# Last pieces of a stage by token tile, and the next stage opened with one tile's products

## The chip, the cores and the metric

The kernel runs on one core of a Trainium2 chip. The metric is device time in microseconds: the median of the runs shown before the change is 951.96 us (three runs, 951.92 to 952.75). The profile is of one execution that took 952.5 us itself; its span, from the first to the last recorded instruction, is 950.5 us. TensorE's clock has two levels, 1.2 and 2.4 GHz; the profile gives the granted clock as a share of the higher one.

## The reference

256 tokens of width 1024 run through two blocks in float32. The first block has two attention layers (differential attention, then stick-breaking attention with shared keys and values). The second block has two layers, each of a mixer and a convolutional feed-forward network, each with a norm ahead and a norm behind:

```python
for layer in range(DEPTH):
    u = rms_norm(x, norm_gains[layer, 0])
    mix = ab_mixer(u, ...) if layer % 2 == 0 else hgrn2_mixer(u, ...)
    x = x + rms_norm(mix, norm_gains[layer, 1])
    u = rms_norm(x, norm_gains[layer, 2])
    ff = conv_ffn(u, ffn_w_up[layer], ffn_conv_w[layer], ffn_conv_b[layer], ffn_w_down[layer])
    x = x + rms_norm(ff, norm_gains[layer, 3])

def conv_ffn(u, w_up, conv_w, conv_b, w_down):
    hdn = causal_dwconv(u @ w_up, conv_w) + conv_b
    gate, val = jnp.split(hdn, 2, axis=-1)
    return (jax.nn.silu(gate) * val) @ w_down
```

`rms_norm(x, g)` is `x * rsqrt(mean(x*x) + 1e-6) * g`. The up weight is 1024 x 5632, the down weight 2816 x 1024.

## The kernel before

**Weights.** All weights are read as 288 pieces of 128x1024 float32, in the order of their use. SP's queue loads them into four raw buffers. ScalarE copies a piece into a high part (`act_hi`, L372; type fp32r, which TensorE multiplies at full rate) and VectorE subtracts that from the raw piece for the low part (`dve_lo`, L381). There are four buffers for such split pieces (`SPLIT`). `pe_take` waits for a high part, `pe_lo` for a low part; a piece's last product marks it `used`, and only then may ScalarE overwrite the buffer. A raw buffer may be loaded again when its low part is made. An activation is split the same way, in high and low features. A product is the sum high*high, high*low and low*high: the low activation is left out against the low weight. `mm` (L399) issues products, `tr` (L408) transposes.

**Stages.** A, B (the first block), AB (mixer 0), FFN0, C (mixer 1), FFN1. Each engine has its own program, written out by hand (`pe_ffn`, `act_ffn`, `dve_ffn` and so on). An engine works through its program in order, and waits stand at the instructions that need another engine's mark. So the order of the lines is the order of the queue.

**The end of a mixer.** The mixer's output has two token tiles (t = 0, 1: 128 tokens each) and two column halves (c = 0, 1), each in a PSUM bank of 128x512. Eight output pieces come in the order `A_OUT`. The last two are taken tile by tile (`pe_last_quarters`, L491). Behind them ScalarE squares the output and makes 1/rms (`act_mix_square`, `act_mix_end`), VectorE multiplies by the gain (`dve_mix_gain`) and adds to the residual `x_res` (`dve_mix_end`, `dve_mix_join`).

**The start of an FFN.** TensorE turns `x_res` (16 transposes of 128x128) so that the columns of the model lie on the partitions. ScalarE copies the turned blocks with a gain into high features and VectorE makes the low ones (`u_both`), in 128x256 operations over both token tiles. The 1/rms of the new norm is not in the features: it multiplies the products as a row. That row is made by VectorE (`dve_rms_diag`, L569: identity times 1/rms, two tiles) and a float32 product with ones on TensorE (`pe_rms_row`); `dve_rms_row` copies it. While it waits for the first features, TensorE runs products of the identity with itself (`pe_idle`).

**Inside an FFN** there are 22 steps. up(j) is 16 products of 512 columns (high weights against high and low features together) and 16 of 256 columns (low weights). ScalarE and VectorE sum the halves, multiply by the 1/rms row (L3086, L3090), run the convolution, silu and the product into `hid`. down(j) is 12 products of 512 columns into four banks; it runs `FFN_LAG` = 4 steps behind. The last two down pieces are taken tile by tile (`pe_down_ends`).

**The start of C** has the same form: turns, fillers, features (`u_t`), and then quarters of a chunk: a quarter is one piece, 24 products of 256 columns. After four quarters VectorE scales the chunk with the row in two 128x512 operations (`dve_feature_rms`, L592) and clamps it (L3389); ScalarE's exponentials and logarithms, k, gates and the decayed q (L3439) follow, and from quarter 13 on `pe_c_level` needs them.

Of the kernel before, what the change touches and what calls it, by code (L numbers as in the profile page):

```python
# [127 lines left out]
FFN_LAG = 4  # L128
# [50 lines left out]
def weight_pieces(a):  # L179
# [49 lines left out]
    return np.stack([p.reshape(P, PIECE) for p in pieces])  # L229

# [40 lines left out]
def build(nc, a, out):  # L271
# [89 lines left out]
    n_pieces = a["pieces"].shape[0]  # L361

    def act_hi():
# [8 lines left out]
        act.q.activation(w_hi[i % SPLIT][:, :], raw[i % RAW][:, :], ACT.Copy).then_inc(act.done, act.mark("hi", i))  # L372

    def dve_lo():

        i = dve.turn
        dve.turn += 1
        if i >= n_pieces:
            return
        dve.wait_ge(act, "hi", i)  # L380
        dve.q.tensor_tensor(w_lo[i % SPLIT][:, :], raw[i % RAW][:, :], w_hi[i % SPLIT][:, :].bitcast(F32),  # L381
                            ALU.subtract).then_inc(dve.done, dve.mark("lo", i))

    def pe_take():

        i = pe.turn
        pe.turn += 1
        pe.wait_ge(act, "hi", i)
        return i, i % SPLIT
# [22 lines left out]

    def pe_idle(n):

        for _ in range(n):
            mm(psum[:, 0, 0:P], ident, ident)
# [60 lines left out]
    def token_products(n, i, t, src_t, bank):  # L477
        hi, lo = (view(w[n % SPLIT], 0, PK, NC) for w in (w_hi, w_lo))
# [11 lines left out]

    def pe_last_quarters(name, c, src_t, u, pair):  # L491

        n2, _ = pe_take()
        pe.wait_ge(dve, u, "lo", 2)
        token_products(n2, 2, 0, src_t, 2 * pair)
        n3, _ = pe_take()
        pe.wait_ge(dve, u, "lo", 3)
        token_products(n3, 3, 0, src_t, 2 * pair).then_inc(pe.done, pe.mark("half0", name, c))
        token_products(n2, 2, 1, src_t, 2 * pair + 1).then_inc(pe.done, pe.mark("used", n2))
        token_products(n3, 3, 1, src_t, 2 * pair + 1).then_inc(pe.done, pe.mark("used", n3))  # L500
        pe.also("half1", name, c)
# [65 lines left out]
    rms_diag, rms_row = view(rms_buf, 0, ST, P), view(rms_buf, S, S)  # L567

    def dve_rms_diag(name):  # L569
        for t in range(ST):  # L570
            dve.wait_ge(act, "rstd", name, t)
            last = dve.q.tensor_scalar(rms_diag[:, t, :], ident, norm_rstd[name][t], None, ALU.mult)
        last.then_inc(dve.done, dve.mark("rms_diag", name))
# [35 lines left out]
    def x_turned(k):  # L609
        return psum[:, 2, 0:S] if k == 1 else psum[:, 4 + k // 2, (k % 2) * S:(k % 2 + 1) * S]  # L610

# [90 lines left out]
    post_sums = {n: tiny(ST) for n in ("ab", "f0", "c", "f1")}  # L702
    post_rstd = {n: tiny(ST) for n in post_sums}
    ffn_sums = tiny(2, ST)
# [985 lines left out]
    def dve_b():  # L1690
        dve.q.wait_ge(in_const, 16)
        for c in range(4):
            for i in range(4):
# [4 lines left out]
                elif (c, i) == (0, 1):  # L1698
                    dve_rms_diag("nb")
# [884 lines left out]
    def pe_ab():  # L2584
# [82 lines left out]
        for n in range(3, 6):  # L2667
            pe_mix0(n)
        pe_last_quarters("mix0", 1, u2_t, "yab", 1)

    def act_ab():
# [108 lines left out]
        act_hi()  # L2780
        act_hi()
        act_mix_first(0, "yab")
        act_hi()
        act_mix_end(0, "ab")

    def dve_ab():
# [4 lines left out]
        dve_rms_diag("n00")  # L2791
# [98 lines left out]
        dve_lo()  # L2890
        dve_lo()
        dve_mix_first(0)
        dve_lo()
        dve_mix_end(0, "ab")
# [14 lines left out]
    mix_gained = view(scr, 4096, ST, D)  # L2909
    mix_sums, mix_part = tiny(2, ST), tiny(ST)  # L2910

    def act_mix_square(l, c, t):
        act.wait_ge(pe, f"half{t}", f"mix{l}", c)
        act.q.activation(normed[:, t, c * NC:(c + 1) * NC], psum[:, 2 * c + t, :], ACT.Square,
                         accum_out=mix_sums[:, c, t:t + 1]).then_inc(act.done, act.mark("mix_sq", l, c, t))

    def dve_mix_gain(l, c, t):
        cs = slice(c * NC, (c + 1) * NC)
        dve.wait_ge(pe, f"half{t}", f"mix{l}", c)
        dve.q.tensor_tensor(mix_gained[:, t, cs], psum[:, 2 * c + t, :], post_gain[:, cs], ALU.mult).then_inc(  # L2920
            dve.done, dve.mark("mix_gain", l, c, t))

    def act_mix_first(l, y):
        act.wait_ge(pe, "turned", y, 3)
        act_mix_square(l, 0, 0)
        act.wait_ge(dve, "mix_gain", l, 0, 1)
        act_mix_square(l, 0, 1)
        act.wait_ge(act, "mix_sq", l, 0, 1)
        act.q.activation(mix_part, mix_sums[:, 0, :], ACT.Identity, scale=1.0 / D, bias=eps1).then_inc(
            act.done, act.mark("mix_part", l))  # L2930

    def dve_mix_first(l):
        dve.q.wait_ge(in_post_gain, 16 * (2 * l + 1))
        dve_mix_gain(l, 0, 1)
        dve.wait_ge(act, "mix_sq", l, 0, 0)
        dve_mix_gain(l, 0, 0)

    def act_mix_end(l, name):
        rstd = post_rstd[name]
        act.wait_ge(act, "mix_part", l)  # L2940
        for t in range(ST):
            act_mix_square(l, 1, t)
            act.wait_ge(act, "mix_sq", l, 1, t)
            act.q.activation(rstd[:, t:t + 1], mix_sums[:, 1, t:t + 1], ACT.Ln, scale=1.0 / D,
                             bias=mix_part[:, t:t + 1]).then_inc(act.done, act.mark("ln", name, t))
            act.wait_ge(act, "ln", name, t)
            act.q.activation(rstd[:, t:t + 1], rstd[:, t:t + 1], ACT.Exp, scale=-0.5).then_inc(
                act.done, act.mark("rstd", name, t))
            if t == 0:
                act_hi()  # L2950

    def act_n2_square(l, name, t):
        norm = f"n{l}2"
        act.wait_ge(dve, name, "x0", t)
        act.wait_ge(dve, name, "x", t)
        act.q.activation(normed[:, t, :], x_res[:, t, :], ACT.Square, accum_out=norm_sums[norm][t]).then_inc(  # L2956
            act.done, act.mark("square", norm, t))
        act.wait_ge(act, "square", norm, t)
        act_rstd(norm_sums[norm][t], D, norm_rstd[norm][t], norm, t)

    def dve_mix_end(l, name):
        for t in range(ST):
            dve.wait_ge(act, "mix_sq", l, 1, t)
            dve_mix_gain(l, 1, t)
            dve.wait_ge(act, "rstd", name, t)
            if t == ST - 1:
                for kk in range(3):
                    dve_mix_join(l, name, kk)
                return
            for c in range(2):  # L2970
                cs = slice(c * NC, (c + 1) * NC)
                dve.wait_ge(dve, "mix_gain", l, c, t)
                dve.q.scalar_tensor_tensor(x_res[:, t, cs], mix_gained[:, t, cs], post_rstd[name][:, t:t + 1],
                                           x_res[:, t, cs], ALU.mult, ALU.add).then_inc(
                    dve.done, dve.mark(name, "x" if c else "x0", t))

    def dve_mix_join(l, name, kk):
        t, cs = ST - 1, slice(kk * S, (kk + 1) * S)
        dve.wait_ge(dve, "mix_gain", l, kk // 2, t)
        dve.q.scalar_tensor_tensor(x_res[:, t, cs], mix_gained[:, t, cs], post_rstd[name][:, t:t + 1],  # L2980
                                   x_res[:, t, cs], ALU.mult, ALU.add).then_inc(dve.done, dve.mark(name, "join", kk))
        if kk % 2:
            dve.also(name, "x" if kk == 3 else "x0", t)

    def pe_x_turn(norm, t, kk):
        for j in range(2):
            k = 2 * kk + j
            last = tr(x_turned(k)[:, t * P:(t + 1) * P], x_res[:, t, k * P:(k + 1) * P])
        if t == ST - 1:
            last.then_inc(pe.done, pe.mark("turned", norm, kk))  # L2990

    def pe_n2_features(l, name, free):

        for kk in range(KT // 2):
            pe.wait_ge(dve, name, "x" if kk // 2 else "x0", 0)
            for step in free(kk):
                pe.wait_ge(*step)
            if kk == 0:
                pe.wait_ge(dve, "mix_gain", l, 1, 0)
            pe_x_turn(f"n{l}2", 0, kk)  # L3000
        pe_idle(3)
        for kk in range(3):
            pe_n2_last(l, name, kk)

    def pe_n2_last(l, name, kk):
        pe.wait_ge(dve, name, "join", kk)
# [875 lines left out]
```

## Time and profile before

| what | before |
|---|---|
| median of three runs | 951.96 us |
| the profiled execution / its span | 952.5 / 950.5 us |
| TensorE busy | 941.1 us (99%) |
| VectorE busy | 756.8 us (80%) |
| ScalarE busy | 617.7 us (65%) |
| chain that ended last | PE 94%, DVE 3%, ACT 2%, DMA 1% |
| granted TensorE clock | 1.00 |
| weight piece, from issue to landing | 3.7 us (median) |

In the timeline each row has a start, the time until the last of its instructions ends, the engine, the line, the operation, output and inputs by the program's names, shapes, and a count. In brackets stand the idle time ahead of it on its engine and what ended that. Rows of several instructions are merged; the step from one instruction to the next is the row's time less the last one's own time, divided by the count less one. PE is TensorE, DVE VectorE, ACT ScalarE, POOL GpSimd, SP the queue that issues the loads. FFN0 begins near 431, C near 618 and FFN1 near 758.

### The profile page before, as it was taken

To read this page: it belongs to the slowest core of one execution; us is meant where nothing else is said; L and a number is where in the kernel's file an instruction comes from. 1 tells how busy PE (TensorE), PEld (TensorE's weight loads), DVE (VectorE), ACT (ScalarE), POOL (GpSimd) and SP (SyncE) were. 2 spreads that over 40 slices of the span, in tenths; PEclk is the share of its full clock that TensorE was granted. 3 is DMA by queue.
4 is the path that set the end of the run, shared out by engine and by line. 5 is a ranking of instruction groups with operands and counts; after the bars stand their busy time and mean duration, and the time that the engine had idled before them with its cause. 6 is when DMAs were issued, how large, how long until landed. Compare 5 with 4: busy or idle time off the path is not lost.

```text
span 950.5 us, 17080 instructions
## 1 busy us (share of the span) xinstructions
PE 941.1 (99%) x6966; PEld 815.5 (86%) x6966; DVE 756.8 (80%) x1210; ACT 617.7 (65%) x1015; POOL 15.5 (2%) x28
## 2 busy tenths in 40 slices
PE   9999999999999999999999999999999999999997
PEld 7877889988889987888888888899888888888886
DVE  5787678556867998778988888877876689888887
ACT  6666776447867765567766666677456577666665
POOL 0000000000000000000000000004000000000000
PEclk9999999999999999999999999999999999999999
DMA  8834555743354443354675666654545556666662
GB/s 297 260 116 142 146 175 144 220 150 112 93 173 120 149 129 117 90 177 138 180 220 186 187 197 187 190 184 149 157 131 160 155 158 196 200 197 186 194 199 89
DMA packets 44653, 158.05 MB, mean 166 GB/s; under 512 B 4896, under 2 KB 6432, under 8 KB 44576
## 3 DMA queue, kind: packets, MB, share of 16 engines
q1 hardware_dynamic: 43568, 154.29, 53.1%
q0 software_dynamic: 576, 2.10, 0.6%
q8 instruction: 54, 0.88, 0.4%
q10 hardware_dynamic: 432, 0.59, 0.3%
q14 instruction: 23, 0.19, 0.1%
HBM read 155.91 MB, written 1.05 MB: 165 GB/s over the span
## 4 chain that ended last, share of the span: by engine, by line
PE 94%; DVE 3%; ACT 2%; DMA 1%; issue 0%; ACTq 0%; DVEq 0%
PE psum L399 92%; PE psum L408 2%; DVE w_lo L381 1%; DMA raw<-in_pieces 1%; ACT scr L1056 0%; ACT u_both L630 0%; DVE scr L3282 0%; DVE x_res L3295 0%; DVE scr L1086 0%; ACT normed L2956 0%; DVE small L1067 0%; ACT u_both L615 0%; ACT normed L3266 0%; ACT u_hi L615 0%; ACT L920 0%
## 5 line engine op out<-in xcount | busy, mean ns | idle before, releaser
L381 DVE TENSOR_TENSOR w_lo<-raw,w_hi 128x1024 fp32r<-128x1024 f32 x287 | 345.6, 1219 | 50.1 <-ACT w_hi L372 49.5
L372 ACT ACTIVATE w_hi<-raw 128x1024 fp32r<-128x1024 f32 x287 | 296.3, 1052 | 42.7 <-PE psum L399 35.4
L399 PE MATMUL psum<-u_both,w_hi 128*128 128x512 f32 x704 | 168.9, 391 | 1.0 <-DVE u_both L621 0.8
L399 PE MATMUL psum<-w_hi,u_hi 128*128 128x512 f32 x400 | 161.5, 404 | 0.4 <-ACT w_hi L767 0.3
L399 PE MATMUL psum<-w_hi,u_lo 128*128 128x512 f32 x400 | 155.9, 391 | 0.0
L399 PEld LDWEIGHTS psum<-u_both,w_hi 128*128 128x128 f32 x704 | 131.1, 188 | 28.4 <-ACT u_both L615 1.2
L399 PE MATMUL psum<-w_lo,u_hi 128*128 128x512 f32 x400 | 123.6, 390 | 0.0
L399 PE MATMUL psum<-u_hi,w_hi 128*128 128x256 f32 x448 | 114.3, 288 | 0.3 <-DVE u_lo L621 0.3
L399 PE MATMUL psum<-u_lo,w_hi 128*128 128x256 f32 x448 | 112.1, 283 | 0.0
L399 PEld LDWEIGHTS psum<-u_both,w_lo 128*128 128x128 f32 x704 | 91.1, 191 | 4.0
L399 PE MATMUL psum<-u_both,w_lo 128*128 128x256 f32 x704 | 92.3, 283 | 0.0
L399 PEld LDWEIGHTS psum<-w_hi,u_hi 128*128 128x128 f32 x400 | 75.1, 188 | 17.8 <-issue 1.8
L399 PEld LDWEIGHTS psum<-w_lo,u_hi 128*128 128x128 f32 x400 | 75.0, 188 | 16.5 <-DVE w_lo L381 0.3
L399 PEld LDWEIGHTS psum<-w_hi,u_lo 128*128 128x128 f32 x400 | 75.3, 188 | 13.8
L399 PEld LDWEIGHTS psum<-u_hi,w_hi 128*128 128x128 f32 x448 | 85.7, 191 | 1.6 <-issue 0.6
L399 PEld LDWEIGHTS psum<-u_lo,w_hi 128*128 128x128 f32 x448 | 85.8, 192 | 0.1
L3081 ACT ACTIVATE scr<-psum 128x512 f32<-128x512 f32 x44 | 26.1, 593 | 90.0 <-PE psum L399 90.0
L3108 DVE SCALAR_TENSOR_TENSOR scr<-scr,cols 128x255 f32<-128x255 f32 (+1 forms) x176 | 73.5, 478 | 0.2
L399 PE MATMUL psum<-u_hi,w_lo 128*128 128x256 f32 x448 | 72.0, 283 | 0.0
L399 PE MATMUL psum<-w_hi,hid_lo 128*128 128x512 f32 x176 | 69.0, 392 | 0.0
L399 PE MATMUL psum<-w_hi,hid_hi 128*128 128x512 f32 x176 | 68.9, 392 | 0.0
L3098 ACT ACTIVATE scr<-scr,cols 128x256 f32<-128x256 f32 x88 | 48.2, 595 | 27.7 <-DVE scr L3090 27.7
(331 smaller groups left out, 1180.2 us busy)
## 6 DMA issues: line engine op xcount, KB each, us to landing
raw<-in_pieces SPq DMA_DIRECT2D x287, 512.0 KB, 3.7
post_gain<-in_norm_gains POOLq DMA_DIRECT2D x4, 512.0 KB, 4.6
x_res<-in_x SPq DMA_DIRECT2D x4, 256.0 KB, 5.7
const<-in_table SPq DMA_DIRECT2D x1, 928.0 KB, 6.3
out_x<-x_res SPq DMA_DIRECT2D x1, 512.0 KB, 2.6
cols<-in_cols SPq DMA_DIRECT2D x1, 384.0 KB, 5.8
raw<-in_pieces ACTq DMA_DIRECT2D x1, 256.0 KB, 5.0
raw<-in_pieces SPq DMA_DIRECT2D x1, 256.0 KB, 4.7
```

Of the source, the lines that this page charges most:

```text
L372: act.q.activation(w_hi[i % SPLIT][:, :], raw[i % RAW][:, :], ACT.Copy).then_inc(act.done, act.mark("hi", i))
L381: dve.q.tensor_tensor(w_lo[i % SPLIT][:, :], raw[i % RAW][:, :], w_hi[i % SPLIT][:, :].bitcast(F32), ALU.subtract).then_inc(dve.done, dve. ...
L399: return pe.q.matmul(o, lhs, rhs, start=start, stop=stop, **kw)
L408: return pe.q.transpose(o, src, ident[0:n, 0:n])
L3081: act.q.activation(up_sum[j % 2], psum[:, bank:bank + 2, 0:S], ACT.Copy).then_inc(act.done, act.mark("up", l, j))
L3098: last = act.q.activation(conv[j % 2][:, i, :], up_sum[j % 2][:, i, :], ACT.Identity, scale=col(f"tap2_{l}", j + i * FT), bias=col(f"bias_ ...
L3108: dve.q.scalar_tensor_tensor(conv[j % 2][:, i, back:], up_sum[j % 2][:, i, 0:S - back], col(f"tap{tap}_{l}", j + i * FT), conv[j % 2][:, i ...
```

## The change

Six things change.

1. `pe_mix_end` takes the last four output pieces of a mixer tile by tile: tile 0 of all four, then tile 1, with tile 0's turns between tile 1's products. Likewise `pe_down_ends` for the last four down pieces. `FFN_LAG` is 5.
2. `pe_ups_first` and `pe_c_first` open the next stage with tile 0's products with high weights of four pieces, in 256 columns (128 high, 128 low features), tile 1's turns between them, then tile 1's, then the low weights. The four pieces stay in the split buffers until then.
3. Features of these norms are made tile by tile, in 128x128 operations. The orders of ScalarE and VectorE are new; VectorE makes the low parts of the first four weight pieces behind the features of both tiles.
4. The first chunk of C has the sums of high and low features in two halves of a bank, and is brought out by a 128x1024 copy on ScalarE and a 128x1024 sum and product on VectorE.
5. At five norms (`nb`, `n00`, `n02`, `n10`, `n12`) the 1/rms row is two transposes of the broadcast 1/rms. `dve_rms_diag` goes.
6. `pe_idle` goes; the sum of the two partial squares behind a stage moves into ScalarE's logarithm as its bias (`act_out_part`, `act_out_rstd`). `u_both` lies in another buffer.

The core of the diff:

```diff
-FFN_LAG = 4
+FFN_LAG = 5
+LAST_DOWN = 4
...
+FFN_AT, C_AT = (116, 222), 182
...
+    def act_split(n):
+        while act.turn < n:
+            act_hi()
...
     def pe_rms_row(name, bank, *free):
-        pe.wait_ge(dve, "rms_diag", name)
         for step in free:
             pe.wait_ge(*step)
         for t in range(ST):
-            last = mm(psum[:, bank, t * P:(t + 1) * P], c_("ones"), rms_diag[:, t, :])
+            pe.wait_ge(act, "rstd", name, t)
+            last = tr(psum[:, bank, t * P:(t + 1) * P], norm_rstd[name][t].broadcast_to([P, P]))
         last.then_inc(pe.done, pe.mark("rms_row", name))
...
+    def pe_mix_end(l, src_t, u):
+        stage, norm, taken = f"mix{l}", f"n{l}2", []
+        for c, i in A_OUT[4:]:
+            n, _ = pe_take()
+            taken.append(n)
+            pe.wait_ge(dve, u, "lo", i)
+            last = token_products(n, i, 0, src_t, 2 * c)
+            if i == 3:
+                last.then_inc(pe.done, pe.mark("half0", stage, c))
+        for n, (c, i) in zip(taken, A_OUT[4:]):
+            if c:
+                for kk in range(2 * i - 4, 2 * i - 2):
+                    pe_tile_turn(norm, stage, 0, kk)
+            token_products(n, i, 1, src_t, 2 * c + 1).then_inc(pe.done, pe.mark("used", n))
+            if i == 3:
+                pe.also("half1", stage, c)
...
+    def act_mix_end(l, y):
+        stage, norm, at = f"mix{l}", f"n{l}2", FFN_AT[l]
         act.wait_ge(pe, "turned", y, 3)
+        act_out_square(stage, 0, 0)
+        act_out_part(stage, 0)
+        act_out_square(stage, 0, 1)
+        act_out_rstd(stage, 0)
+        act_split(at + 1)
+        act_out_square(stage, 1, 0)
+        act_out_part(stage, 1)
+        for kk in range(2):
+            act_tile_feature(norm, 0, kk, u_both)
+        act_split(at + 2)
+        for kk in range(2, 4):
+            act_tile_feature(norm, 0, kk, u_both)
+        act_out_square(stage, 1, 1)
+        act_out_rstd(stage, 1)
+        act_split(at + 4)
+        for kk in range(4):
+            act_tile_feature(norm, 1, kk, u_both)
+        act_rms(norm, stage)
+        act_split(at + 5)
...
+        dve_out_gain(stage, 0, 0)
+        dve_out_gain(stage, 0, 1)
+        dve_out_add(stage, 0)
+        dve_out_gain(stage, 1, 0)
+        for kk in range(4):
+            dve_tile_feature(norm, 0, kk, u_both)
+        dve_out_gain(stage, 1, 1)
+        dve_out_add(stage, 1)
+        for kk in range(4):
+            dve_tile_feature(norm, 1, kk, u_both)
+        dve_split(at + 4)
...
+    def pe_ups_first(l):
...
+        for j in range(2):
+            for part in range(2):
+                taken.append(pe_take()[0])
...
+                tile_high(j, part, 0)
+                if j:
+                    for kk in (2 * part, 2 * part + 1):
+                        pe_tile_turn(norm, stage, 1, kk)
         for part in range(2):
...
+            tile_high(0, part, 1)
+        lows(0)
+        for part in range(2):
+            tile_high(1, part, 1)
+        pe_rms_row(norm, 7, (dve, norm, "lo", 3))
+        lows(1)
...
+    def pe_c_first():
...
+        for i in range(4):
+            taken.append(pe_take()[0])
+            tile_high(i, 0)
+            if i >= 2:
+                for kk in (2 * i - 4, 2 * i - 3):
+                    pe_tile_turn(norm, "f0", 1, kk)
+        for i in range(4):
+            tile_high(i, 1)
+        for i, n in enumerate(taken):
+            if i == 2:
+                pe_rms_row(norm, 7, (dve, norm, "lo", 3))
...
+    def act_c_first():
+        act.wait_ge(pe, "first", "C")
+        act.q.activation(fe[:, 0:4, :], psum[:, 0:4, S:2 * S], ACT.Copy).then_inc(act.done, act.mark("C.first"))
+
+    def dve_c_first():
+        hs = heads_of(0)
+        dve.wait_ge(act, "C.first")
+        dve.q.tensor_tensor(fe[:, hs, :], psum[:, 0:4, 0:S], fe[:, hs, :], ALU.add).then_inc(
+            dve.done, dve.mark("ev", "C", 0))
...
+        dve.q.tensor_tensor(fe[:, hs, :], fe[:, hs, :], rms_row.unsqueeze(1).broadcast_to([P, 4, S]), ALU.mult).then_inc(
+            dve.done, dve.mark("C.first"))
...
     def act_c():
...
+        act_split(C_AT + 4)
+        for kk in range(4):
+            act_tile_feature("n10", 1, kk, u_c)
+        act_rms("n10", "f0")
+        act_split(C_AT + 6)
+        act_c_first()
```

## Rows read from the trace of the kernel before

**Rows 1.** The page, part 1: the engine, busy us, share of the span, instructions.
```profile
PE 941.1 (99%) x6966; PEld 815.5 (86%) x6966; DVE 756.8 (80%) x1210; ACT 617.7 (65%) x1015; POOL 15.5 (2%) x28
```
**Rows 2.** Timeline of TensorE from mixer 0 into FFN0.
```profile
419.93 0.39 PE L399 MATMUL psum<-w_hi,u_hi 128*128 128x512 f32 x1
...
432.06 0.83 PE L399 MATMUL psum<-first 128*128 128x128 f32 x6
...
434.48 1.26 PE L399 MATMUL psum<-u_both,w_hi 128*128 128x512 f32 x4 [0.38 <-DVE u_both L621]
...
440.89 0.71 PE L399 MATMUL psum<-rms_buf,const 128*128 128x128 f32 x4
441.36 3.90 PE L399 MATMUL psum<-u_both,w_hi 128*128 128x512 f32 x16
...
447.01 3.82 PE L399 MATMUL psum<-u_both,w_hi 128*128 128x512 f32 x16
450.66 2.08 PE L399 MATMUL psum<-u_both,w_lo 128*128 128x256 f32 x16
```
**Rows 3.** Timeline of ScalarE and VectorE, single operations in several places.
```profile
431.01 0.60 ACT L2914 ACTIVATE normed<-psum 128x512 f32<-128x512 f32 x1 [0.46 <-PE psum L399]
...
438.94 1.23 DVE L381 TENSOR_TENSOR w_lo<-raw,w_hi 128x1024 fp32r<-128x1024 f32 x1
...
624.15 2.30 ACT L630 ACTIVATE u_hi<-psum,cols 128x256 fp32r<-128x256 f32 x6 [1.28 <-PE psum L408]
...
625.02 2.44 DVE L641 SCALAR_TENSOR_TENSOR u_lo<-psum,cols,u_hi 128x256 fp32r<-128x256 f32 x6 [0.24 <-ACT u_hi L630]
...
323.49 2.14 ACT L2108 ACTIVATE scr<-psum,small 128x128 f32<-128x128 f32 x8
...
338.35 1.12 DVE L2187 TENSOR_SCALAR scr<-psum,scr 128x128 f32<-128x128 f32 x4
```
**Rows 4.** Timeline of all engines, the first steps of FFN0.
```profile
445.18 0.69 DVE L3090 TENSOR_TENSOR scr<-scr,rms_buf 128x512 f32<-128x512 f32 x1
...
449.75 0.68 DVE L3086 TENSOR_TENSOR scr<-psum,scr 128x512 f32<-128x512 f32 x1
...
458.14 3.82 PE L399 MATMUL psum<-u_both,w_hi 128*128 128x512 f32 x16
...
458.36 1.05 ACT L372 ACTIVATE w_hi<-raw 128x1024 fp32r<-128x1024 f32 x1
...
461.45 0.68 DVE L3086 TENSOR_TENSOR scr<-psum,scr 128x512 f32<-128x512 f32 x1
```
**Rows 5.** Timeline of TensorE from FFN0 into C.
```profile
617.98 0.39 PE L399 MATMUL psum<-w_lo,hid_hi 128*128 128x512 f32 x1
...
618.92 1.50 PE L399 MATMUL psum<-first 128*128 128x128 f32 x12
...
622.22 0.36 PE L399 MATMUL psum<-u_hi,w_hi 128*128 128x256 f32 x1 [0.28 <-DVE u_lo L621]
...
623.73 1.25 PE L408 MATMUL psum<-first,x_res 128*128 128x128 f32 x10
...
635.33 0.28 PE L399 MATMUL psum<-u_hi,w_hi 128*128 128x256 f32 x1
```
**Rows 6.** Timeline of VectorE and TensorE in C, from the first chunk to level 0.
```profile
637.58 0.69 DVE L3389 TENSOR_SCALAR scr<-scr 128x1024 f32<-128x1024 f32 x1
...
662.12 1.23 DVE L3439 TENSOR_TENSOR scr<-feat,scr 128x1024 f32<-128x1024 f32 x1 [1.13 <-ACT feat L3432]
...
664.77 0.19 PE L399 MATMUL psum<-scr,feat 128*32 128x16 f32 x1
```
**Rows 7.** Timeline of ScalarE, the end of the kernel.
```profile
946.43 0.29 ACT L540 ACTIVATE small<-small 128x1 f32<-128x1 f32 x1 [0.23 <-DVE small L3288]
```
**Rows 8.** Timeline of TensorE, the start of the kernel.
```profile
1.00 3.78 PE L399 MATMUL psum<-rms_buf 128*128 128x128 f32 x16 [1.00 <-POOL rms_buf L809]
...
5.47 0.72 PE L399 MATMUL psum<-rms_buf 128*128 128x128 f32 x5
```

More of the change, by code:

```diff
@@ L361, in build @@
     n_pieces = a["pieces"].shape[0]
+    slot = [i % SPLIT for i in range(n_pieces)]
     def act_hi():
@@ L566, in build @@
     rms_buf = sb("rms_buf", 2 * S)
[L567 to L573, printed above, removed]
+    rms_row = view(rms_buf, S, S)
     def pe_rms_row(name, bank, *free):
-        pe.wait_ge(dve, "rms_diag", name)
         for step in free:
@@ L610, in x_turned, with pe_x_turn @@
         return psum[:, 2, 0:S] if k == 1 else psum[:, 4 + k // 2, (k % 2) * S:(k % 2 + 1) * S]
+    def pe_x_turn(norm, t, kk):
+        for j in range(2):
+            k = 2 * kk + j
+            last = tr(x_turned(k)[:, t * P:(t + 1) * P], x_res[:, t, k * P:(k + 1) * P])
+        if t == ST - 1:
+            last.then_inc(pe.done, pe.mark("turned", norm, kk))
     def act_first_features(name, dst, gain):
@@ L2666, in pe_ab @@
         pe_yab(3)
-        for n in range(3, 6):
-            pe_mix0(n)
-        pe_last_quarters("mix0", 1, u2_t, "yab", 1)
+        pe_mix0(3)
+        pe_mix_end(0, u2_t, "yab")
     def act_ab():
@@ L2938, in act_mix_end @@
[L2938 to L3006, printed above, removed]
-        pe_x_turn(f"n{l}2", ST - 1, kk)
@@ new lines, in dve_out_add, with pe_tile_turn @@
+    def dve_out_add(stage, t):
+        dve.wait_ge(act, "rstd", stage, t)
+        for c in range(2):
+            cs = slice(c * NC, (c + 1) * NC)
+            dve.wait_ge(dve, "gain", stage, t, c)
+            dve.q.scalar_tensor_tensor(x_res[:, t, cs], gained[stage[:-1]][:, t, cs], post_rstd[stage][:, t:t + 1],
+                                       x_res[:, t, cs], ALU.mult, ALU.add).then_inc(
+                dve.done, dve.mark(stage, "x" if c else "x0", t))
+    def pe_tile_turn(norm, stage, t, kk):
+        pe.wait_ge(dve, stage, "x" if kk // 2 else "x0", t)
+        if t:
+            pe.wait_ge(dve, norm, "lo", 0, kk)
+        elif norm == "n10" and kk >= 2:
+            pe.wait_ge(dve, norm, "lo", 0, kk - 2)
+        for k in (2 * kk, 2 * kk + 1):
+            last = tr(tile_turned(norm, t, k), x_res[:, t, k * P:(k + 1) * P])
+        last.then_inc(pe.done, pe.mark("turned", norm, t, kk))
@@ L3180, in pe_down_ends @@
-        down_tile(n0, FT - 2, 1, 1).then_inc(pe.done, pe.mark("used", n0))
-        pe.also("down", l, FT - 2)
-        down_tile(n1, FT - 1, 1, 1).then_inc(pe.done, pe.mark("used", n1))
-        pe.also("down", l, FT - 1)
-        pe.also("ffn", l, 1, 1)
-    def pe_ffn(l, name, free):
-        norm = f"n{l}2"
-        pe_n2_features(l, name, free)
-        for j in range(FT + FFN_LAG - 2):
-            if j < FT:
-                if j:
-                    pe_up(l, j)
-                else:
-                    pe_up_first(l, j, name)
-            if j == 0:
-                pe_rms_row(norm, 7, (dve, norm, "lo", 3))
+        stage, ends, taken = f"f{l}", range(FT - LAST_DOWN, FT), {}
@@ new lines, in pe_down_ends @@
+        for j in ends:
+            n, _ = pe_take()
+            taken[j] = n
+            pe.wait_ge(dve, "hid", l, j)
+            for c in range(2):
+                down_hi(n, j, 0, c)
+                if c == 0:
+                    pe_lo(n)
+                last = down_lo(n, j, 0, c)
+                if j == FT - 1:
+                    last.then_inc(pe.done, pe.mark("half0", stage, c))
+        for j in ends[:-2]:
+            for c in range(2):
+                down_hi(taken[j], j, 1, c)
+                last = down_lo(taken[j], j, 1, c)
+            last.then_inc(pe.done, pe.mark("used", taken[j]))
+            pe.also("down", l, j)
@@ new lines, in pe_down_ends @@
+        for c in range(2):
+            if l == 0:
+                for kk in (2 * c, 2 * c + 1):
+                    pe_tile_turn("n10", stage, 0, kk)
+            for j in ends[-2:]:
+                down_hi(taken[j], j, 1, c)
+                last = down_lo(taken[j], j, 1, c)
+                if c:
+                    last.then_inc(pe.done, pe.mark("used", taken[j]))
+                    pe.also("down", l, j)
+                elif j == FT - 1:
+                    last.then_inc(pe.done, pe.mark("half1", stage, 0))
@@ L3197, in pe_ffn @@
+        pe.also("half1", stage, 1)
+    def pe_ffn(l):
+        pe_ups_first(l)
+        for j in range(2, FT + FFN_LAG - LAST_DOWN):
+            if j < FT:
+                pe_up(l, j)
             if j >= FFN_LAG:
@@ L3318, in dve_ffn_join @@
[L3318 to L3326 removed]
+        dve_out_gain(stage, 0, 0)
@@ L3328, in pool_ffn @@
+        dve_out_gain(stage, 0, 1)
+        dve_out_add(stage, 0)
+        if l == 0:
+            for kk in range(2):
+                dve_tile_feature("n10", 0, kk, u_c)
+        dve_out_gain(stage, 1, 0)
+        if l == 0:
+            for kk in range(2, 4):
+                dve_tile_feature("n10", 0, kk, u_c)
+        dve_out_gain(stage, 1, 1)
+        dve_out_add(stage, 1)
     def pool_ffn(l, x):
         pool_post_gain(l, 3, (dve, x, "x", 0), (dve, x, "x", 1))
-    N10 = [(u_t, gain_of("n10"))]
+    uc_t = (u_c[:, :, 0, :], u_c[:, :, 1, :])
@@ L3675, in pe_c @@
                     pe_feature("yc", normed, kk, [(dve, "C.y", 0)])
-        for n in range(6):
+        for n in range(4):
             pe_mix1(n)
@@ L3731, in act_c @@
                 act_feature("yc", 1, YC)
-        for n in range(7):
+        for n in range(5):
             act_hi()
@@ L3796, in dve_c @@
                 dve_feature("yc", 1, YC)
-        for n in range(7):
+        for n in range(5):
             dve_lo()
```

439 lines of the change are left out of this document (179 added, 260 removed).

## Prediction

> **What bounds the kernel now.** I read the page first: TensorE is busy 941.1 us of a span of 950.5 [rows 1], and the chain that ended last is nearly all TensorE. So the time is its instruction stream plus the gaps in it, and ScalarE and VectorE matter only where they make it late. Then I listed the products by their starts. Inside a stage a 512-column product follows the last after 0.227 us ((3.82-0.40)/15) and a 256-column one after 0.12 ((2.08-0.28)/15) [rows 2], without gaps. The gaps stand at the three places where one stage hands over to the next, and there the timeline of all engines says what ends last. From the start of tile 0 in the last four output pieces (419.93, called T below) to the start of up(2) (447.01) pass 27.08 us [rows 2]. The work in them is 48 products of 0.227, 16 turns of 0.109 and two up steps of 5.56 (both worked out below) and a 1/rms row of 0.47 (441.36-440.89), together 24.2. So 2.85 us are lost, 1.8 of them between 432.06 and 434.48, where six filler products and waits stand around six turns [rows 2]. The hand-over into FFN1 has the same order of work, and I count it the same.
>
> **The change, part by part, against the profiled time of 952.5.**
>
> *Unit prices.* A weight copy on ScalarE takes 1.05 us and its low half on VectorE 1.23; in a queue I count 0.95 and 1.13. A square takes 0.60 and 0.1 for its sum behind it; a 128x256 feature 0.365 on ScalarE ((2.30-0.48)/5) and 0.39 on VectorE. The change halves the features to 128x128 and doubles their number. No such feature is in the trace; the nearest rows with that shape from PSUM take 0.255 ((2.14-0.36)/7) and 0.26 ((1.12-0.34)/3) [rows 3, 4]. From below, half of the old price is 0.18; from above, the old price itself. I take 0.255 and 0.27: 16 halved ones then cost 4.1 us on ScalarE where 8 cost 2.9.
>
> *Into FFN0 and FFN1.* Products of two 128-column halves in place of one 512-column product: 64 x 0.12 for 32 x 0.227, +0.3 us. The row's transposes, 2 x 0.109, replace 0.47: -0.25. With no wait at all up(2) would start at T+24.3. I followed the queues as the new code orders them. TensorE: tile 0 of four pieces to T+5.4, then tile 1 with eight turns to T+11.8, tile 0's highs of up(0) to T+13.7, where it needs the third weight copy. ScalarE can begin tile 1's first square only at T+8.35; behind it stand the partial sum, four features, a copy, four features, the second square, ln and exp, and only then that copy: 0.7+0.3+1.0+0.95+1.0+0.7+0.45+1.05 = 6.1, so T+14.5. TensorE waits **0.8**. The turns of tile 1 follow at T+15.4 and T+16.8. VectorE has eight low features behind them, and the new order puts the low halves of the weights after all of these: the first one is done at T+20.25, where TensorE wants it at T+19.6: **0.66**. The features themselves cost 0.3 on the way and the second low half 0.2. Together 1.95 of stalls and some tenths of latency: up(2) starts at T+26.4, **0.7 earlier** than before.
>
> That is not kept. Before, VectorE ended the first product with the 1/rms row at 445.87, 1.14 us ahead of up(2); after, I get T+26.14, only 0.22 ahead. In the steps without a down product VectorE needs 5.85 us a step ((461.45-449.75)/2) where TensorE needs 5.56 ((458.14-447.01)/2), so it falls back 0.29 each time, and the weight copies of the second half follow it. At up(4) that copy ends at 459.41 and is needed 8 products after 458.14, at 459.96: 0.55 to spare [rows 4]. After: 0.55-0.92 = -0.37, and the longer lag adds one more step without a down product: **-0.66**. From the first down product on, TensorE's step is 2.7 longer and VectorE catches up, so it ends there. Net per FFN **-0.05**. The late low halves also hold back SP's transfers, since a raw buffer is free only behind its low half: the fifth piece can be fetched from T+20.3 and lands 3.7 later (the page's median), 2.4 ahead of up(2), so I add nothing; a slower landing is a cost I have not counted. The last four down steps by tile hold the same 48 products; by the same count the last low half is there when tile 0 wants it, with nothing to spare.
>
> *FFN0 into C.* The last product starts at 617.98 and the fourth quarter of C at 635.33. The last product's 0.23, 96 products of 0.12, 16 turns of 0.109 ((1.25-0.27)/9) and the row's 0.47 make 13.9 of these 17.35, so 3.4 are lost, 3.1 of them between 618.92 and 622.22 [rows 5]. In the new order tile 0 is finished under tile 1's products. I count two waits there, 0.28 for the features ahead of the last turns and 0.77 for the third weight copy, which ScalarE reaches behind its squares and features. With the shorter row, quarter 4 starts 3.4-1.05+0.25 = 2.6 earlier, bounded by 3.65 without waits. But the first chunk now comes in two halves of a bank: a 128x1024 copy on ScalarE, a 128x1024 sum and a 128x1024 product on VectorE (1.06+1.23+1.23) instead of two 128x512 operations of 1.28 together, and two more weight halves queue ahead of them. Its clamp, which ended at 638.27, comes 1.0 later though its products end 2.6 earlier. From it a chain of ScalarE and VectorE leads to q decayed (662.12 to 663.35), which the first level needs. TensorE reached that level at 664.77, with 1.4 to spare [rows 6]. So of 2.6 only 1.4-1.0 = **0.4** stay; the rest becomes a wait ahead of level 0 or at a late weight copy. If the chunk's chain were not later, it would be 1.4; if the chain were earlier with the products, up to 2.6.
>
> *The other 1/rms rows and the end.* Two more norms get the transposed row where TensorE has no gap: 2 x **-0.25**. VectorE also drops its scaled identities (0.28 each), which hide under its slack there. At the end the sum of the two partial squares leaves VectorE: ln starts after a wait of 0.23 for it [rows 7]. Some of that stays as ScalarE's wait for its own square, so between 0 and -0.23; I take **-0.14**. The filler products that go are in the losses above.
>
> Sum: -0.05 x 2 - 0.4 - 0.5 - 0.14 = **-1.15**, to 951.3. The median of the runs shown, 951.96, lies 0.5 below the profiled execution, so I predict **950.8**.
>
> *The clock.* The granted clock is 1.00 throughout. The first 16 products of the span, with TensorE idle before, follow each other after 0.225 us; the same form does it after 0.11 at 5.47 [rows 8], which are the lower and the higher level of 1.2 and 2.4 GHz. The change takes the fillers out and leaves waits of up to 0.8 us. By the sum the clock stays. The Trainium skill ("TensorE: Matmul & The Clock Gate", "Part 1: The HAM clock gate") says that throttled is the default and that activity releases the gate, so missing filler speaks against this change. No row of this kernel shows a fall after a wait of that length inside the work.
>
> **Rivals.**
>
> 1. *The hand-overs run close to TensorE's own rate.* If ScalarE and VectorE are done earlier than I count, because waits overlap better than a serial queue says, an FFN gains up to 2.8 and C 1.4, limited by the slack at level 0. All of it: 952.5-5.6-1.4-0.65 = 944.9, median 944.3; half of it about 947.6. For it: VectorE and ScalarE have gaps in these windows. Against it: each wait above is a sum of measured durations in one queue.
> 2. *Slower: the halved features.* If each costs what the old 128x256 one does, 16 of them are 1.8 us longer on ScalarE (16 x 0.11) and 1.9 on VectorE, and in an FFN the low halves behind them, hence up(2), come that much later; the step's surplus of VectorE hands it on. Each FFN +1 to +1.9, C +1: 953.4 to 955.5 as median. It decides from about 0.36 a feature. Against it: the shape's rows at 0.255 and 0.26.
> 3. *Slower: the clock falls at a hand-over.* The products behind it run at the lower level; 16 cost 1.8 us more there by the first row of the span, so about 2 us a place, 6 for three: 956.8. Against it: the wait of 0.38 ahead of 434.48 [rows 2] left the clock at 1.00.
> 4. *Nothing moves:* every stall merely changes its name. 951.9, inside the forecast's own range.
>
> **How the numbers follow.** What can be told from no change here is 0.2%, 1.9 us: 950.06 to 953.86. The forecast with rival 4 has 0.48 and its own range 949.4 to 952.4 (terms of 0.3 in each FFN, 0.5 in C); rival 1 has 0.34 between 944 and 949, rival 2 0.14, rival 3 0.04. Faster takes rival 1 and a part of the forecast's lower end, 0.40; slower most of rivals 2 and 3, 0.16; same 0.44. The range reaches from 946.6, past the half-way case of rival 1, to 954.8, most of rival 2.
>
> **What would show it.** The six, six and twenty filler products are gone and the granted clock stays 1.00 in every window. Up(2) starts about 26.4 us after tile 0 of the last four pieces, with a wait of 0.8 for ScalarE's weight copy and of 0.7 for VectorE's low half ahead of it; with rival 1 it starts below 25.5, with rival 2 above 27.3. The steps up(3) to up(5) show waits for a weight copy of 0.6 together. Quarter 4 of C starts 2.6 earlier against the end of the FFN, and level 0 only 0.4 earlier, with a new wait ahead of it. I am wrong in the mechanism if the waits in the hand-overs are for x_res or for the weights' transfers instead, or if level 0 moves with quarter 4.

## The result: 0.74% slower, and the profile after

The changed kernel takes 959.72 us (median of 4 runs, 958.75 to 959.98), the kernel before 952.36 beside it. The ratio is 1.0074, with a 95% interval of 1.0062 to 1.0086. I had predicted 950.8, in a range from 946.6 to 954.8: wrong, and on the wrong side. The span of the profiled execution is 957.98 us, 7.44 longer.

The page after: busy us, share and instructions; the granted clock in 40 slices; the chain that ended last.

```profile
PE 941.0 (98%) x6988; PEld 814.4 (85%) x6988; DVE 757.8 (79%) x1214; ACT 624.4 (65%) x1046; POOL 15.5 (2%) x28
...
PEclk9999999999999999999999999999999999999999
...
PE 86%; ACT 6%; DVE 5%; DMA 2%; issue 1%; ACTq 0%; SPq 0%
```

TensorE is busy as long as before [rows 1]; the 7.4 us are all waits, and the chain now runs 14% of the span over other engines, 6% before. The waits by engine and releaser, in us, times and longest:

```profile
PE psum L412 <- ACT w_hi L377: 5.7, 7, 1.0
PE psum L412 <- DVE scr L3114: 1.9, 2, 1.1
...
ACT w_hi L377 <- DMA raw<-in_pieces: 15.0, 11, 2.4
```

The last line is the one to look at. ScalarE waits 15.0 us for transfers of weight pieces, 9.3 of them in FFN0, C and FFN1. In the kernel before it was less than half, in five waits that all lie between 136 and 271 us, ahead of FFN0:

```profile
ACT w_hi L372 <- DMA raw<-in_pieces: 7.0, 5, 2.3
```

Timeline of TensorE after, the products that open each stretch and the waits in them:

```profile
419.53 0.39 PE L412 MATMUL psum<-w_hi,u_hi 128*128 128x512 f32 x1
...
434.13 1.23 PE L412 MATMUL psum<-u_both,w_hi 128*128 128x256 f32 x8 [0.71 <-ACT w_hi L377]
...
439.97 2.36 PE L412 MATMUL psum<-u_both,w_lo 128*128 128x256 f32 x16 [0.39 <-DVE w_lo L390]
...
447.46 2.09 PE L412 MATMUL psum<-u_both,w_hi 128*128 128x512 f32 x8 [1.08 <-DVE scr L3114]
450.50 2.11 PE L412 MATMUL psum<-u_both,w_hi 128*128 128x512 f32 x8 [0.95 <-ACT w_hi L377]
...
621.77 0.39 PE L412 MATMUL psum<-w_lo,hid_hi 128*128 128x512 f32 x1
...
635.50 1.12 PE L412 MATMUL psum<-u_c,w_hi 128*128 128x256 f32 x8
...
669.46 0.74 PE L412 MATMUL psum<-scr,feat 128*32 128x16 f32 x64 [0.50 <-DVE scr L3462]
...
751.91 0.39 PE L412 MATMUL psum<-w_hi,u_hi 128*128 128x512 f32 x1
...
779.58 0.47 PE L412 MATMUL psum<-u_both,w_hi 128*128 128x512 f32 x1 [0.82 <-DVE scr L3114]
...
952.68 0.39 PE L412 MATMUL psum<-w_lo,hid_hi 128*128 128x512 f32 x1
```

They answer to rows 2, 5 and 6; the second FFN's of the kernel before are these:

```profile
747.03 0.39 PE L399 MATMUL psum<-w_hi,u_hi 128*128 128x512 f32 x1
...
774.12 0.40 PE L399 MATMUL psum<-u_both,w_hi 128*128 128x512 f32 x1
...
945.09 0.39 PE L399 MATMUL psum<-w_lo,hid_hi 128*128 128x512 f32 x1
```

From such starts comes the table: how much longer a stretch is than in the kernel before. T0 and T1 are the first products of tile 0 in the last four pieces of the mixers. In the new order eight turns (0.87) stand ahead of FFN0's last product instead of behind it; they are moved to the stretch behind. The last two columns are two of the experiments below.

| stretch | predicted | changed | five raw buffers | four buffers, four edits |
|---|---|---|---|---|
| start to T0 (two 1/rms rows) | -0.50 | -0.40 | -0.47 | -0.79 |
| T0 to up(2) of FFN0 | -0.70 | +0.85 | -0.40 | -1.22 |
| up(2) to FFN0's last product | +0.66 | +2.47 | +1.38 | +1.15 |
| from there to level 0 of C | -0.40 | +1.77 | -0.45 | -2.60 |
| level 0 to T1 | 0 | +0.19 | +0.04 | -0.19 |
| T1 to up(2) of FFN1 | -0.70 | +0.58 | -0.39 | -1.23 |
| up(2) to the last product | +0.66 | +2.13 | +1.04 | +0.83 |
| last product to the end | -0.14 | -0.15 | -0.14 | -0.15 |
| sum | -1.12 | +7.44 | +0.61 | -4.20 |

The two openings of the FFNs, the steps behind them and C are where the prediction fails. What happens there is on ScalarE and VectorE. ScalarE at the start of FFN0:

```profile
443.62 1.06 ACT L377 ACTIVATE w_hi<-raw 128x1024 fp32r<-128x1024 f32 x1 [2.28 <-DMA raw<-in_pieces]
444.70 1.28 ACT L3238 ACT_TABLE_LOAD   x1
445.99 0.60 ACT L3109 ACTIVATE scr<-psum 128x512 f32<-128x512 f32 x1
...
449.41 1.04 ACT L377 ACTIVATE w_hi<-raw 128x1024 fp32r<-128x1024 f32 x1
```

VectorE in the same stretch, and SP's queue:

```profile
438.70 4.62 DVE L390 TENSOR_TENSOR w_lo<-raw,w_hi 128x1024 fp32r<-128x1024 f32 x4
446.62 0.69 DVE L3114 TENSOR_TENSOR scr<-psum,scr 128x512 f32<-128x512 f32 x1 [3.30 <-ACT scr L3109]
...
439.99 9.92 SPq L827 DMA_DIRECT2D raw<-in_pieces  x5
```

Read it from VectorE's first line. The low half of the first of the four pieces ends at 439.92, because it stands behind all features. Only then may its raw buffer be loaded with the fifth piece: SP issues that transfer at 439.99. It lands 3.6 us later, and ScalarE, whose next instruction is the copy of this piece, waits 2.28 us and copies it at 443.62. Behind this copy stand a table load of ScalarE and the copy that brings up(0) out of PSUM (445.99). VectorE waits 3.30 for that, adds the halves at 446.62, and only this frees the banks that up(2) needs: TensorE waits at 447.46. The convolution of up(0) follows as late, and the next weight copy (449.41) behind it: TensorE waits again at 450.50.

In C the same happens with the fifth to eighth piece. ScalarE there, then VectorE:

```profile
634.27 1.06 ACT L377 ACTIVATE w_hi<-raw 128x1024 fp32r<-128x1024 f32 x1 [2.34 <-DMA raw<-in_pieces]
636.21 1.06 ACT L377 ACTIVATE w_hi<-raw 128x1024 fp32r<-128x1024 f32 x1 [0.88 <-DMA raw<-in_pieces]
637.17 1.01 ACT L3389 ACTIVATE scr<-psum 128x1024 f32<-128x1024 f32 x1
638.89 1.06 ACT L377 ACTIVATE w_hi<-raw 128x1024 fp32r<-128x1024 f32 x1 [0.71 <-DMA raw<-in_pieces]
```

```profile
639.98 1.23 DVE L390 TENSOR_TENSOR w_lo<-raw,w_hi 128x1024 fp32r<-128x1024 f32 x1 [1.46 <-ACT w_hi L377]
641.12 1.22 DVE L3394 TENSOR_TENSOR scr<-psum,scr 128x1024 f32<-128x1024 f32 x1
...
643.63 0.69 DVE L3412 TENSOR_SCALAR scr<-scr 128x1024 f32<-128x1024 f32 x1
```

The chunk's products end near 635.7, but its copy waits behind two late weight copies, and its sum behind the low half of a third.

### The profile page after: what moved, and what is told of

It reads as the page before. It is cut to its first block, busy times and chain, and to the rows that moved or that the text cites. A ratio compares the mean times of both kernels' runs of the same rounds, so it can differ in the third digit from the quotient of the medians.

```text
span 958.0 us, 17162 instructions
## 1 busy us (share of the span) xinstructions
PE 941.0 (98%) x6988; PEld 814.4 (85%) x6988; DVE 757.8 (79%) x1214; ACT 624.4 (65%) x1046; POOL 15.5 (2%) x28
## 4 chain that ended last, share of the span: by engine, by line
PE 86%; ACT 6%; DVE 5%; DMA 2%; issue 1%; ACTq 0%; SPq 0%
PE psum L412 84%; PE psum L421 2%; DMA raw<-in_pieces 2%; DVE w_lo L390 2%; ACT w_hi L377 2%; ACT u_both L2957 1%; ACT normed L2910 0%; ACT scr L1052 0%; DVE scr L3441 0%; ACT u_c L2957 0%; ACT L3238 0%; DVE feat L3435 0%; DVE u_both L2964 0%; DVE scr L1082 0%; ACT scr L3128 0%
## 5 line engine op out<-in xcount | busy, mean ns | idle before, releaser
L377 ACT ACTIVATE w_hi<-raw 128x1024 fp32r<-128x1024 f32 x287 | 296.5, 1052 | 50.5 <-PE psum L412 34.9
L412 PE MATMUL psum<-u_both,w_hi 128*128 128x512 f32 (+1 forms) x768 | 172.0, 374 | 5.5 <-ACT w_hi L377 3.3
L412 PE MATMUL psum<-w_hi,u_hi 128*128 128x512 f32 x336 | 135.4, 404 | 0.4 <-ACT w_hi L763 0.3
L412 PE MATMUL psum<-w_hi,u_lo 128*128 128x512 f32 x336 | 130.9, 391 | 0.0
L412 PE MATMUL psum<-w_lo,u_hi 128*128 128x512 f32 x336 | 103.8, 390 | 0.0
L412 PE MATMUL psum<-u_hi,w_hi 128*128 128x256 f32 x320 | 81.7, 288 | 0.0
L412 PE MATMUL psum<-u_lo,w_hi 128*128 128x256 f32 x320 | 80.0, 283 | 0.0
L412 PEld LDWEIGHTS psum<-w_hi,u_lo 128*128 128x128 f32 x336 | 63.2, 188 | 11.6
L412 PEld LDWEIGHTS psum<-u_hi,w_hi 128*128 128x128 f32 x320 | 61.1, 191 | 1.1 <-issue 0.6
L3114 DVE TENSOR_TENSOR scr<-psum,scr 128x512 f32<-128x512 f32 x44 | 30.3, 689 | 39.3 <-ACT scr L3109 39.3
L412 PEld LDWEIGHTS psum<-u_lo,w_hi 128*128 128x128 f32 x320 | 61.2, 191 | 0.1
```

The lines of the kernel that those rows point to most:

```text
L377: act.q.activation(w_hi[slot[i]][:, :], raw[i % RAW][:, :], ACT.Copy).then_inc(act.done, act.mark("hi", i))
L412: return pe.q.matmul(o, lhs, rhs, start=start, stop=stop, **kw)
L3114: dve.q.tensor_tensor(up_sum[j % 2], psum[:, bank:bank + 2, S:2 * S], up_sum[j % 2], ALU.add).then_inc(dve.done, dve.mark("up_read", l, j))
```

## The experiments

Theory A is what stands above: late low halves, late transfers, and work that needs no transfer queued behind the copy that does. Rival B is that the halved features overload ScalarE and VectorE in their new order; rival C that TensorE itself needs the late piece. The first four kernels ran side by side (before: 952.11).

**First low half earlier, in the FFNs.** VectorE idles 1.7 us ahead of tile 1's features; the first low half fits there.

```diff
         dve_out_add(stage, 1)
+        dve_split(at + 1)
         for kk in range(4):
             dve_tile_feature(norm, 1, kk, u_both)
```

> In both FFNs the low half of the first weight piece is made ahead of tile 1's features instead of behind them (VectorE idles 1.7 us there in the changed kernel). Theory A (the late low halves hold back the raw buffers, so the fifth piece lands late, and ScalarE stands at its copy with the copy of up(0) queued behind it): the wait of 2.3 us for the transfer goes, up(2) starts about 26.0 us after tile 0 of the last four pieces instead of 27.9, and each FFN gains 1.7 to 2.5: about 955.5. Rival B (the halved features and their order overload VectorE and ScalarE, whatever the transfers do): the low half moves, the rest stays, under 1 us in all: 959.

Measured: 954.67 us, ratio 1.0028 (1.0018 to 1.0038). SP's queue, ScalarE and TensorE:

```profile
435.47 14.58 SPq L827 DMA_DIRECT2D raw<-in_pieces  x6
...
440.94 1.04 ACT L377 ACTIVATE w_hi<-raw 128x1024 fp32r<-128x1024 f32 x1
442.00 1.28 ACT L3239 ACT_TABLE_LOAD   x1
443.30 0.60 ACT L3110 ACTIVATE scr<-psum 128x512 f32<-128x512 f32 x1
```

```profile
445.07 2.00 PE L412 MATMUL psum<-u_both,w_hi 128*128 128x512 f32 x8
447.81 2.12 PE L412 MATMUL psum<-u_both,w_hi 128*128 128x512 f32 x8 [0.74 <-ACT w_hi L377]
```

The wait for the transfer is gone: SP issues it at 435.47 in place of 439.99. Up(2) starts 25.86 after T0 (419.21 here) as theory A has it. Moving one VectorE instruction in each FFN gave back 5 of the 7.4 us.

**Fifth copy behind up(0).** Here the piece stays late, and only what stood behind it moves.

```diff
         act_rms(norm, stage)
-        act_split(at + 5)
```

> In both FFNs ScalarE's copy of the fifth weight piece is taken from the end of the mixer's part and comes behind the copy of up(0). The transfer itself is as late as in the changed kernel. Theory A (the queue behind the waiting copy is what costs): the copy still starts about 24 us after tile 0 of the last four pieces, but up(0) is brought out 3 us earlier; up(2) starts at about 26.6 instead of 27.9 and the wait at its second half (1.1 us) goes: about 2.4 per FFN, 955. Rival C (TensorE itself waits for the late piece): no change, 959.7. Rival B (overload of VectorE by the features): no change either.

Measured: 954.03, ratio 1.0020 (1.0011 to 1.0030). ScalarE and TensorE:

```profile
441.28 1.28 ACT L3237 ACT_TABLE_LOAD   x1
442.57 0.60 ACT L3108 ACTIVATE scr<-psum 128x512 f32<-128x512 f32 x1
443.57 1.06 ACT L377 ACTIVATE w_hi<-raw 128x1024 fp32r<-128x1024 f32 x1 [0.40 <-DMA raw<-in_pieces]
```

```profile
446.14 3.82 PE L412 MATMUL psum<-u_both,w_hi 128*128 128x512 f32 x16
```

The copy starts at 443.57, as late as in the changed kernel, and yet up(2) starts 1.3 earlier and has no wait at its second half. That rules out C and shows that the loss in the FFNs is not the transfer but the place of its wait in ScalarE's queue. Up(2) starts 26.7 after T0 in both FFNs, as early as with five buffers below.

**First low half earlier, in C.**

```diff
+        dve_split(C_AT + 1)
         for kk in range(4):
             dve_tile_feature("n10", 1, kk, u_c)
```

> Only C: the low half of its first weight piece is made ahead of tile 1's features. Theory A: the waits of ScalarE for transfers at the fifth to seventh piece (2.3, 0.9 and 0.7 us) shrink by 2 or more in sum, the first chunk's copy comes about 1.7 earlier, its sum about 2.4, level 0 about 2 earlier: 957.7. Rival B (the 128x1024 copy, sum and product of the first chunk themselves make the chain late): the waits go, level 0 moves by less than 0.5: 959.5.

Measured: 957.66, ratio 1.0056 (1.0041 to 1.0071). VectorE:

```profile
638.64 1.22 DVE L3394 TENSOR_TENSOR scr<-psum,scr 128x1024 f32<-128x1024 f32 x1
```

The chunk's sum comes 2.5 earlier, 2.3 of them against FFN0's end, and level 0 is 2.3 nearer to that end (45.41 for 47.69): theory A in C too.

**Five raw buffers**, with the changed order left as it is.

```diff
-RAW, SPLIT, AHEAD = 4, 4, 2
+RAW, SPLIT, AHEAD = 5, 4, 2
```

> The changed kernel with five raw buffers in place of four, no other edit: a transfer no longer waits for the low half four pieces back. Theory A: the fifth piece is there in all three hand-overs; both FFNs gain about 2.4 and C about 2: 953. Rival B (overload by features and chunk operations): ScalarE's waits for transfers go, from 15 us to 7 or less, and the time stays above 958.

Measured: 952.52, ratio 1.0003 (0.9994 to 1.0013). ScalarE's waits for pieces under L377 fall from 15.0 us to 1.5. None is left in the FFNs; the two that are left stand in C (0.59 ahead of 631.91 and 0.93 ahead of 636.25). B is out as the cause of the 7 us, since all features and their order are still there. ScalarE's waits and its copy, TensorE's up(2) and level 0:

```profile
ACT w_hi L377 <- DMA raw<-in_pieces: 1.5, 2, 0.9
...
441.20 1.06 ACT L377 ACTIVATE w_hi<-raw 128x1024 fp32r<-128x1024 f32 x1
```

```profile
446.14 4.09 PE L412 MATMUL psum<-u_both,w_hi 128*128 128x512 f32 x16
...
469.27 0.40 PE L412 MATMUL psum<-w_hi,hid_hi 128*128 128x512 f32 x1
...
664.83 0.22 PE L412 MATMUL psum<-scr,feat 128*32 128x16 f32 x3 [0.50 <-DVE scr L3462]
```

This kernel is the one that I had in effect predicted: the table's columns for the prediction and for five raw buffers differ by 0.3 in an opening and by 0.4 to 0.7 in the steps behind it.

The next four ran side by side too (before: 951.98).

**The control: five raw buffers before the change.**

> Control: the kernel before the change with five raw buffers. Its ScalarE waits only 7 us for transfers, most of it in the first stages where four buffers more or less only fill earlier. Theory A (only the changed order makes the transfers late): 951.5 to 952.3, within 0.5 of the kernel before. Rival E (a fifth buffer is worth several us in any order, so the run with it proves nothing): 948 or less.

Measured: 951.96, ratio 1.0000 (0.9990 to 1.0009). The fifth buffer is worth nothing in the old order, so the 7 us that it gave above belong to the new one. ScalarE's 7.0 us of waits under L372 are gone there too, and the time is the same, so those waits cost nothing.

**The 1/rms row alone**, on the kernel before.

```diff
-        pe.wait_ge(dve, "rms_diag", name)
         for step in free:
             pe.wait_ge(*step)
         for t in range(ST):
-            last = mm(psum[:, bank, t * P:(t + 1) * P], c_("ones"), rms_diag[:, t, :])
+            pe.wait_ge(act, "rstd", name, t)
+            last = tr(psum[:, bank, t * P:(t + 1) * P], norm_rstd[name][t].broadcast_to([P, P]))
...
```

`dve_rms_diag` and its four calls go with it.

> The kernel before the change with one part of it alone: the 1/rms row by two transposes at all five norms. By my prediction 0.25 us less on TensorE at each, all of it in its own stream at two norms, and 0.28 x 2 less on VectorE: between -0.5 (two norms) and -1.25 (five): 951.2. If a transpose of a broadcast operand costs as much as the float32 product, no change: 952.1.

Measured: 951.18, ratio 0.9992 (0.9983 to 1.0002): as predicted in size, and not to be told from no change by time alone. TensorE's line for the row at FFN0 and the products behind it show the price, 0.13 where it was 0.47 [rows 2]. Up(2) starts only 0.20 nearer to T0, since the 16 products behind the row take 4.09 where they took 3.90.

```profile
440.65 0.38 PE L408 MATMUL psum<-first,small 128*128 128x128 f32 x2
440.78 4.09 PE L399 MATMUL psum<-u_both,w_hi 128*128 128x512 f32 x16
```

**Five buffers and the three edits of order.**

> Five raw buffers and the three order edits of the runs before (first low half ahead of tile 1's features in both FFNs and in C, fifth copy behind up(0)). With five buffers no transfer is late, so what these edits still move is the order of VectorE and ScalarE alone. Theory A: the wait of 0.55 us for the first low half goes, up(0) is brought out about 1 us earlier, so VectorE is as far ahead of up(2) as before the change and the losses of about 0.9 us up to the first down product mostly go; C gains up to 1: 949.5. Rival D (after the transfers, nothing but TensorE's own stream is left): same as with five buffers alone, 952.5.

Measured: 950.34, ratio 0.9984 (0.9975 to 0.9994), a smaller gain than expected. No wait for a transfer is left under L377, and the order of VectorE and ScalarE still gave some 2 us: the wait for the first low half went, and up(2) starts 25.86 after T0. C gained nothing, where I had expected up to 1 (from FFN0's last product to level 0 45.42, with five buffers alone 45.47). The two waits that five buffers had left there are gone, and level 0 comes no earlier.

**The chunk's sum first.** In C, VectorE adds and scales the first chunk ahead of the low half of the seventh piece.

```diff
+            if s == 4:
+                dve_c_f(0)
             if s != 13:
                 dve_split(C_AT + 3 + s)
-            if s in (4, 8):
-                dve_c_f(s // 4 - 1)
+            if s == 8:
+                dve_c_f(1)
```

> The kernel before this one in the list, with VectorE's sum and product of C's first chunk ahead of the low half of its seventh piece instead of behind it. The chain from the chunk to level 0 is made of ScalarE and VectorE alone, and TensorE waits about 2 us in three places in it. Theory A (that chain, not TensorE, sets level 0): 1.5 to 2 below its neighbour, 947.8. Rival D: no change, or a new wait of TensorE for the low half.

Measured: 948.54, ratio 0.9964 (0.9951 to 0.9977), 1.8 below its neighbour. VectorE's sum and TensorE's level 0:

```profile
633.48 1.22 DVE L3394 TENSOR_TENSOR scr<-psum,scr 128x1024 f32<-128x1024 f32 x1 [0.29 <-ACT scr L3389]
```

```profile
661.82 0.74 PE L412 MATMUL psum<-scr,feat 128*32 128x16 f32 x64
```

The sum comes 2.0 earlier than in its neighbour (635.46), and level 0 has no wait ahead of it any more: its chain, not TensorE, had set it.

**Four buffers and all four edits**, and **the third copy earlier** (five buffers, all four edits), side by side (before: 952.07).

```diff
+        act_split(at + 3)
         act_out_square(stage, 1, 1)
         act_out_rstd(stage, 1)
```

> All four order edits on the changed kernel, with its four raw buffers. Theory A: what the fifth buffer gave can also be had by order where a low half is early enough; in the FFNs the first low half is 4 us earlier, but the second to fourth stay behind the features, so the sixth and seventh piece are still late in part. Between the kernel with five buffers and all edits (948.5) and the changed one: 949 to 951. If the buffer count were what matters and the order nothing: about 954.

> Five buffers, all four order edits, and in both FFNs ScalarE's third weight copy ahead of tile 1's second square instead of behind it. TensorE's wait of 0.87 us for that copy goes; tile 1's residual comes 1 us later, so up to 0.6 of it comes back as a wait ahead of tile 1's turns, and VectorE's features shift by as much. Theory A: 0 to 0.5 per FFN, 947.5 to 948.5. Rival: the later residual costs more than the wait, 949.

Measured: 948.07, ratio 0.9961 (0.9947 to 0.9976), for four buffers; 948.53, 0.9964 (0.9952 to 0.9975), for the third copy earlier. The first is better than I expected. ScalarE still waits for transfers, but 5.8 us of it lie ahead of 170 us, as most do in the kernel before, and none lie in the opening of an FFN:

```profile
ACT w_hi L377 <- DMA raw<-in_pieces: 7.4, 8, 2.2
```

The 1.3 us that it waits in C cost nothing there: level 0 comes 43.32 after FFN0's last product, with five buffers and the same order 43.34. So order alone does it, and this version beats the kernel before by 4 us and the changed one by some 12. The second gained nothing, for a reason that I had overlooked:

```profile
434.03 1.20 PE L412 MATMUL psum<-u_both,w_hi 128*128 128x256 f32 x8 [0.90 <-DVE scr L2930]
```

The products of up(1) also wait until VectorE has read tile 1's second half out of their banks (L2930), and that comes behind the square which I had put off.

## Why the prediction was wrong

**The step that failed** is the sentence on SP's transfers in the part on the FFNs: "the fifth piece can be fetched from T+20.3 and lands 3.7 later, 2.4 ahead of up(2), so I add nothing". The times in it are right: the copy starts at T0+24.09 (443.62 less 419.53, where T0 is the prediction's T). The comparison is wrong. I compared the landing with TensorE's first use of the piece, not with the place of its copy in ScalarE's queue, which is ahead of the table load and of up(0). With the step's own landing at T+24.0 and the operations behind it as the trace shows them (1.06, 1.28, 0.60, 0.69), up(2) comes at T+27.6, not T+26.4; it came at T+27.93. Waits for the weights' transfers are one of the signs that the prediction named for a wrong mechanism. For C the step was not made at all. The price, by five buffers against four, is 959.72 less 952.52 where both stand beside nearly the same kernel before: some 7 us.

**What held.** The waits of TensorE in the opening were 0.87 for the third copy (predicted 0.8), 0.29 for features (0.3) and 0.55 for the low half (0.66). With transfers out of the way up(2) starts T0+26.68 (26.4), the loss up to the first down product is 0.87 (469.27-446.14 less four steps of 5.565; 0.66), and level 0 gains 0.45 (0.4). Quarter 4 of C starts 13.73 after FFN0's last product, 14.60 with the turns, where it was 17.35 [rows 5]: 2.75 earlier (2.6), in the changed kernel itself, and all of it and more is lost again at level 0. The end is 0.15 shorter (0.14).

**What was mis-sized.** Behind the first down product FFN0 loses another 0.5 with five buffers, FFN1 0.2; I had none. In FFN0 0.3 of it stands at the second four of the eight turns: from their start to the second product behind them pass 0.94 us (617.49 to 618.43), at the first four 0.67 (615.65 to 616.32). The rest I have not followed. With five buffers 1.7 us are left to the forecast, 0.6 of them in the openings of the FFNs and 1.1 in the steps behind; so the transfers explain some 7 of the 8.9 us by which 950.8 was missed. One sum is off by itself: 64 products of 0.12 for 32 of 0.227 are 0.4 more, not 0.3. And no run shows the 0.5 for the two rows ahead of T0: with the row alone T0 comes at 419.74, with a fifth buffer and the old row at 419.61, against 419.93.

**The rivals.** Rival 2 has the sign and at most half of the size (955.5 for 959.7), and is not what happened: halved features follow each other after 0.25 on ScalarE (four in 1.12 to 1.14, the last 0.37) and after 0.26 on VectorE. The Trainium skill ("VectorE: DVE Perf Modes", "The TRN2 errata — SBUF-src ops pay a fixed extra latency per instruction") gives ScalarE 172 cycles at 1.2 GHz plus one an element for a source in PSUM, by estimate 0.25 us for 128; the trace agrees in the step from one to the next, 0.25. Rival 3 did not happen either. The windows around the waits of the changed kernel (us, then busy us by engine, and the granted clock behind POOL's):

```profile
433.00:436.00 3.00, 2.29 (x20) 2.09 (x19) 1.57 (x3) 2.41 (x5) 0.53 (x1) 1.00 0.02 5
446.00:452.00 6.00, 3.97 (x19) 2.84 (x17) 5.31 (x9) 4.18 (x7) 0.00 (x0) 1.00 0.53 182
```

With no filler and waits of up to 1.08 us the granted clock stays at the higher level. Rival 1 is a part of what the edited orders reach: -4.2 in the span.

## What to carry to other kernels

In this kernel a transfer was late when the instruction that waits for it came up in ScalarE's queue, not when TensorE used its data; so for each piece that a change delays, look at what is queued behind its first consumer. Moving a buffer's last reader back moves the next load of that buffer back with it (here the low half's end from 435.39 to 439.92 and the load's issue from 435.47 to 439.99, in the first experiment and the changed kernel). A stretch that got 2.7 us shorter on the busiest engine can be worth nothing where a chain of two other engines sets its end; give that chain's instructions the places ahead of bulk work.

## What the runs showed of the hardware

Two transposes of a 128x1 column, broadcast to 128x128, took TensorE 0.13 us up to the next product, where the float32 products with ones took 0.47; the 16 products behind took 0.2 longer, so 0.20 was gained. T0 differs by up to 0.5 us between the changed kernel and its edits, which have the same instructions ahead of it (419.14 to 419.62), so a difference of less than that between two spans tells nothing by itself.
